# Gate products in quarters inside the attention rounds, negated scores, remainders on VectorE

### Which function is being tuned?

```python
h = rms_norm(x, g_attn_pre) * (1 + scale_a) + shift_a
proj = h @ w_in        # [q|k|v of neighbourhood attention, latents, gate logits g_na|g_mla (2 x 1024)]
o_na  = neighborhood_attention(q, k, v, bias)       # softmax over 256 keys
o_mla = mla_attention(latents ...)                  # softmax over 256 keys
gates = sigmoid(concat(g_na, g_mla) + b_gate)
merged = gates[:, :1024] * (o_na @ w_na_up) + gates[:, 1024:] * (o_mla @ w_mla_up)
x = x + gate_a * rms_norm(merged @ w_out, g_attn_post)
h = rms_norm(x, g_ffn_pre) * (1 + scale_f) + shift_f
y = moe(h)                                          # top 4 of 32 experts, D_FF 1024
x = x + gate_f * rms_norm(y, g_ffn_post)
# shift, scale, gate (six vectors of 1024) = silu(c) @ w_ada + b_ada
```

### What was edited?

The 48 gate products of a column block become four parts of 12, one in each round, between the scores and the product with v; each part is one half of the contraction for one tile. Gates get banks 4 and 5, scores and transposes banks 0 to 3. Scores are stored with their sign turned, the smallest one replaces the largest, and the exponential takes a scale of -1; the separate negation goes. VectorE makes the gate remainders. The four units of w_ada vector 2, its product and its drain stand ahead of the rounds; the other twelve units are spread over the rounds that end with no vector.

```diff
+    mod(2)
     job("dve", "s", 0)
     job("dve", "s", 1)
     for n in range(16):
         job("act", "pT", n)
         if n + 2 < 16:
             job("dve", "s", n + 2)
+        if n % 4 >= 2:
+            job("dve", "gate", n // 4, n % 4 - 2)
...
 ADA_LATE = (2, 4, 3, 5)
-MOD_AFTER = {4: 2, 8: 4, 12: 3, 15: 5}
+MOD_AFTER = {4: 4, 9: 3, 14: 5}
+ADA_AT = [n for n in range(14) if n not in MOD_AFTER]
+
+
+def ada_at(n):
+
+
+    if n not in ADA_AT:
+        return None
+    return 3 + ADA_AT.index(n) // 4, ADA_AT.index(n) % 4
...
+    units += [("ada", 2, u, "dve") for u in range(4)]
     units += [("uq", u, ("pe", ("uq", 1, 1))[u]) for u in range(2)] + [("ukv", 0, ("ukv", 1, 1))]
+    units.append(("gate", 0, 0, "pe"))
     for n in range(16):
-        units.append(("ada", ADA_LATE[n // 4], n % 4, "dve"))
-        if n % 4 == 2:
-            units += [("gate", n // 4, u, ("pe", ("gate", n // 4, 1))[u]) for u in range(2)]
+        if ada_at(n):
+            units.append(("ada", ADA_LATE[ada_at(n)[0] - 2], ada_at(n)[1], "dve"))
+        if n % 4 == 0:
+            units.append(("gate", n // 4, 1, ("gate", n // 4, 1)))
+        if n % 4 == 2 and n < 12:
+            units.append(("gate", n // 4 + 1, 0, "pe"))
...
+        elif key[0] == "gate":
+            bank = 4 + key[2]
         else:
-            bank, turn = turn % 6, turn + 1
+            attention = key[0] in ("s", "pT") or key in late_mods
+            bank, turn = turn % (4 if attention else 6), turn + 1
...
+            start_acc(2)
             for tt in range(TT):
...
-                    ins = act.activation(p_sb[:, n % 2, hh], s_sb[:, n % 2, hh], ACT.Exp,
-                                         bias=nmx[:, n % 2, hh:hh + 1], accum_out=lsum[:, 2 * n + hh:2 * n + hh + 1])
+                    ins = act.activation(p_sb[:, n % 2, hh], s_sb[:, n % 2, hh], ACT.Exp, scale=-1.0,
+                                         bias=least[:, n % 2, hh:hh + 1], accum_out=lsum[:, 2 * n + hh:2 * n + hh + 1])
                 ins.then_inc(exps, 1)
 
+            make_hi(act, "gate", 0, 0)
             softmax(0)
             softmax(1)
             for n in range(16):
@@ -872,8 +879,10 @@
                 act.activation(pT[:, n % 2], b[:].rearrange("p (c t) -> p c t", c=4), ACT.Copy).then_inc(out_act, 1)
                 if n + 2 < 16:
                     softmax(n + 2)
-                if n % 4 < 2:
-                    make_hi(act, "gate", n // 4, n % 4)
+                if n % 4 == 1:
+                    make_hi(act, "gate", n // 4, 1)
+                if n % 4 == 3 and n < 15:
+                    make_hi(act, "gate", n // 4 + 1, 0)
...
+            for u in range(4):
+                ada_unit(2, u)
             for tt in range(TT):
...
-                    ins = dve.scalar_tensor_tensor(s_sb[:, n % 2], b[:].rearrange("p (h k) -> p h k", h=2), NA_D ** -0.5,
-                                                   tab[:, 2 * hp:2 * hp + 2, j0:j0 + 4, :].rearrange("p h r c -> p h (r c)"), ALU.mult, ALU.add)
+                    ins = dve.scalar_tensor_tensor(s_sb[:, n % 2], b[:].rearrange("p (h k) -> p h k", h=2), -(NA_D ** -0.5),
+                                                   tab[:, 2 * hp:2 * hp + 2, j0:j0 + 4, :].rearrange("p h r c -> p h (r c)"), ALU.mult, ALU.subtract)
                 else:
-                    ins = dve.tensor_scalar(s_sb[:, n % 2], b[:].rearrange("p (h k) -> p h k", h=2), QK ** -0.5, None, ALU.mult)
+                    ins = dve.tensor_scalar(s_sb[:, n % 2], b[:].rearrange("p (h k) -> p h k", h=2), -(QK ** -0.5), None, ALU.mult)
                 ins.then_inc(out_dve, 1)
                 drained(dve, "s", n)
-                link(dve.tensor_reduce(mx[:, n % 2], s_sb[:, n % 2], AX, ALU.max))
-                dve.tensor_scalar(nmx[:, n % 2], mx[:, n % 2], -1.0, None, ALU.mult).then_inc(negmax, 1)
-
+                dve.tensor_reduce(least[:, n % 2], s_sb[:, n % 2], AX, ALU.min).then_inc(negmax, 1)
+
+            dve.wait_ge(gain_post_in, 16)
+            mod_drain(2)
+            make_lo(dve, "gate", 0, 0)
             scores(0)
             scores(1)
+            dve.wait_ge(bgate_in, 16 * TT)
             for n in range(16):
                 if n + 2 < 16:
                     scores(n + 2)
-                ada_unit(2 + n // 4, n % 4)
+                if n % 4 == 1:
+                    make_lo(dve, "gate", n // 4, 1)
+                if n % 4 == 3 and n < 15:
+                    make_lo(dve, "gate", n // 4 + 1, 0)
+                if ada_at(n):
+                    ada_unit(*ada_at(n))
+                if n % 4 >= 2:
+                    tt = n % 4 - 2
+                    b = take(dve, "dve", "gate", n // 4, tt)
+                    g = gates[:, tt, (n // 4) * BANK:(n // 4 + 1) * BANK]
+                    dve.tensor_tensor(g, b[:], g, ALU.add).then_inc(out_dve, 1)
...
-                if not whole[1]:
+                if not whole[1] and last_use:
                     last_product.then_inc(pe_used, 1)
...
+            def gate_part(n):
+
+
+                g, u, tt = n // 4, n % 4 // 2, n % 2
+                b = bank("gate", g, tt) if u else open_bank(pe, "gate", g, tt)
+                split_product(("gate", g, u), [b[:]], lambda nb, i, part, w: (h_parts[part][:, 4 * u + i, tt * P:(tt + 1) * P], w[:, i]),
+                              (u == 0, u == 1), tt == 1)
+
+            mod(2)
             scores(0)
             scores(1)
             for n in range(16):
@@ -1486,6 +1513,7 @@
                 ins.then_inc(full_f, 1)
                 if n + 2 < 16:
                     scores(n + 2)
+                gate_part(n)
                 drained(pe, "pT", n)
...
-                if n % 4 == 2:
-                    two_tiles(("gate", n // 4), [("gate", n // 4, t) for t in range(TT)])
```

More of the change, by code:

```diff
@@ L109, in front_jobs @@
             job("dve", "s", n + 2)
+        if n % 4 >= 2:
+            job("dve", "gate", n // 4, n % 4 - 2)
         if n % 4 == 3:
             job("dve", "o", n // 4)
-        if n % 4 == 2:
-            for tt in range(TT):
-                job("dve", "gate", n // 4, tt)
         if n in MOD_AFTER:
@@ L207, in build @@
     bank_last = {}
+    late_mods = [("mod", v, half) for v in MOD_AFTER.values() for half in range(2)]
     for key, eng in jobs:
@@ L235, in build @@
         st = tile("st", [P, 96])
-        mx = tile("mx", [P, 2, 2])
-        nmx = tile("nmx", [P, 2, 2])
+        least = tile("least", [P, 2, 2])
         lsum = tile("lsum", [P, 32])
@@ L337, in build @@
         acc_clear, turned_hi = sem("acc_clear"), sem("turned_hi")
-        front_hi, front_lo, front_lo_pool = sem("front_hi"), sem("front_lo"), sem("front_lo_pool")
+        front_hi, front_lo = sem("front_hi"), sem("front_lo")
         csig, sc_made, ms, var, rstd = (sem(n) for n in ("csig", "sc_made", "ms", "var", "rstd"))
@@ L435, in make_lo @@
             eng.tensor_tensor(lo_of(*name)[:, 0:n], unit_at(*name)[:, 0:n], hi_of(*name)[:, 0:n].bitcast(F32),
-                              ALU.subtract).then_inc(front_lo_pool if name[0] == "gate" else front_lo, 1)
+                              ALU.subtract).then_inc(front_lo, 1)
         def made_lo(eng, *name):
[L439 to L444, removed]
+            eng.wait_ge(front_lo, split_names.index(name) + 1)
         def filled(eng, *key):
@@ L660, in _ @@
                 pool.wait_ge(qrope, tt + 1)
-            for i in range(2, 6):
+            filled(pool, "hT", 0, 0)
+            pool.dma_start(gbc[:, 0, :], g_ffn_pre.to_broadcast([P, D])).then_inc(gain_pre_in, 16)
+            for i in range(3, 6):
                 start_acc(i)
[L663 to L670, removed]
+                if i == 3:
                     drained(pool, "mod", 2, 1)
                     pool.dma_start(gbc[:, 1, :], g_ffn_post.to_broadcast([P, D])).then_inc(gain_post_in, 16)
-            for u in range(2):
-                make_lo(pool, "gate", 3, u)
             filled(pool, "gate", 3, 1)
@@ L1140, in _ @@
                                       linv[:, 8 * a:8 * a + 8].unsqueeze(2).to_broadcast([P, 8, 64]), ALU.mult).then_inc(out_dve, 1)
[L1141 to L1147, removed]
                 if n in MOD_AFTER and MOD_AFTER[n] != 3:
@@ L1151, in _ @@
                     else:
-                        dve.wait_ge(gain_post_in, 16 if MOD_AFTER[n] == 2 else 32)
+                        dve.wait_ge(gain_post_in, 32)
                     mod_drain(MOD_AFTER[n])
@@ L1357, in _, with split_product @@
                     drained(pe, "hT", tt, q)
-            def split_product(name, banks, operands, whole):
+            def split_product(name, banks, operands, whole, last_use=True):
                 arrived(pe, *name)
```

### What did one profiled run look like?

The page is one execution under the profiler, slowest core; times in us unless marked ns, Lnnn a source line. Parts: engine busy times, 40 slices in busy tenths (PEclk is TensorE's granted clock), DMA queues, the critical chain, the costliest instruction groups (busy, mean ns, idle before and its releaser), DMA issues.

```text
span 1411.2 us, 17255 instructions
## 1 busy us (share of the span) xinstructions
PE 1241.5 (88%) x5940; PEld 604.4 (43%) x5941; DVE 535.7 (38%) x614; ACT 341.5 (24%) x487; POOL 212.1 (15%) x334
## 2 busy tenths in 40 slices
PE   0499877786779999999999999999898899999993
PEld 0287656565623434343434344334232343444431
DVE  3652677764512414232232324324233242212243
ACT  1232322353312212221212122222221222111222
POOL 4022332210311101110101111111120110100000
PEclk9699788898589999999999999999999999999997
DMA  9845455564469999999898999999999999998892
GB/s 271 322 124 179 143 195 198 183 227 162 184 274 412 421 416 403 379 423 421 355 421 340 366 370 423 421 422 421 422 422 422 422 421 422 422 383 304 343 392 76
DMA packets 77284, 470.13 MB, mean 333 GB/s; under 512 B 7968, under 2 KB 8112, under 8 KB 27584
## 3 DMA queue, kind: packets, MB, share of 16 engines
q1 hardware_dynamic: 74432, 460.10, 82.4%
q0 software_dynamic: 2816, 9.55, 2.1%
HBM read 466.99 MB, written 2.62 MB: 333 GB/s over the span
## 4 chain that ended last, share of the span: by engine, by line
PE 74%; DMA 14%; DVE 6%; ACT 3%; issue 2%; SPq 1%; ACTq 0%; DVEq 0%
PE bank L1617 31%; PE bank L1631 16%; DMA t_ring<-in_w 11%; PE bank L1375 10%; PE bank L1591 5%; DMA t_ring<-in_w_ada 3%; PE bank L1676 3%; PE bank L1646 1%; PE bank L1604 1%; DVE a_acc L1015 1%; PE bank L1495 1%; PE bank L1471 1%; ACT t_ring_lo L426 1%; SPq L553 1%; DVE t_nmx L1126 1%
## 5 line engine op out<-in xcount | busy, mean ns | idle before, releaser
L1617 PE MATMUL bank<-t_ring,a_tok 128*64 128x512 f32 x1216 | 275.2, 598 | 9.8 <-DMA t_ring<-in_w 9.8
L1631 PE MATMUL bank<-t_ring,a_uT 128*64 128x512 f32 x1152 | 257.8, 598 | 19.0 <-issue 10.2
L1617 PE MATMUL bank<-a_more_ring,a_tok 128*64 128x512 f32 x1152 | 259.7, 599 | 0.3
L1262 DVE SCALAR_TENSOR_TENSOR a_ys_lo<-bank,a_share,a_ys_hi 64x512 fp32r<-64x512 f32 x128 | 90.5, 746 | 227.4 <-ACT a_ys_hi L948 226.4
L964 ACT ACTIVATE a_lin<-bank 128x512 f32<-128x512 f32 x64 | 38.3, 598 | 528.5 <-PE bank L1617 523.1
L1617 PEld LDWEIGHTS bank<-t_ring,a_tok 128*64 128x64 f32 x1216 | 84.2, 137 | 184.4 <-issue 184.0
L1288 DVE TENSOR_SCALAR a_glu<-bank 128x512 f32<-128x512 f32 x64 | 41.8, 689 | 316.9 <-PE bank L1617 316.9
L1631 PEld LDWEIGHTS bank<-t_ring,a_uT 128*64 128x64 f32 x1152 | 81.0, 137 | 182.7 <-issue 182.7
L1617 PEld LDWEIGHTS bank<-a_more_ring,a_tok 128*64 128x64 f32 x1152 | 78.3, 137 | 153.0 <-issue 152.8
L948 ACT ACTIVATE a_ys_hi<-bank,a_share 64x512 fp32r<-64x512 f32 x128 | 80.5, 677 | 230.8 <-PE bank L1631 230.0
L752 POOL COPY a_pick<-a_which_e 128x1 f32 (+1 forms) x32 | 6.0, 188 | 638.6 <-PE bank L1617 638.5
(11 more groups left out here) (221 smaller groups left out, 1286.1 us busy)
## 6 DMA issues: line engine op xcount, KB each, us to landing
t_ring<-in_w SPq DMA_DIRECT2D x256, 1024.0 KB, 12.6
a_more_ring<-in_w SPq DMA_DIRECT2D x128, 1024.0 KB, 11.7
t_ring<-in_w_ada SPq DMA_DIRECT2D x24, 1024.0 KB, 5.2
t_ring<-in_w_in SPq DMA_DIRECT2D x14, 1024.0 KB, 5.9
t_ring<-in_w_out SPq DMA_DIRECT2D x4, 1024.0 KB, 4.9
a_gates<-in_b_gate POOLq DMA_DIRECT2D x2, 1024.0 KB, 26.0
t_ring<-in_w_na_up SPq DMA_DIRECT2D x2, 1024.0 KB, 4.9
t_ring<-in_w_mla_up SPq DMA_DIRECT2D x2, 1024.0 KB, 4.8
```

What stands on the lines that cost most here:

```text
L1262: dve.scalar_tensor_tensor(ys_lo[rows, g, part], ps[4 + g][rows, :], share[rows, g, part:part + 1], ys_hi[rows, g, part].bitcast(F32), ALU ...
L1617: ins = pe.matmul(ps[2 * g + c // 2][h * HALF:(h + 1) * HALF], tok[:, g, k, x], w[:, c * BANK:(c + 1) * BANK], start=False, stop=(k == KD ...
L1631: ins = pe.matmul(ps[4 + g][rows * HALF:(rows + 1) * HALF], uT[:, g, 2 * (blk // 2) + k, blk % 2], w[:, k, part * BANK:(part + 1) * BANK], ...
```

### How fast was the old version?

| what | value |
|---|---|
| time, median of 3 runs | 1418.7 us (1417.12 to 1419.14) |
| the profiled execution: time / span | 1413.01 us / 1411.2 us |
| TensorE busy over the span | 1241.5 us (88%) |
| VectorE busy | 535.7 us (38%) |
| ScalarE busy | 341.5 us (24%) |
| GpSimd busy | 212.1 us (15%) |
| mean DMA rate | 333 GB/s |

### Did it help?

Run time went down by 1.2%.

The kernel took 1400.3 us (median of 4 runs, 1398.7 to 1401.8) against 1417.9 us before (4 runs). The ratio is 0.988, with a 95% interval of 0.9858 to 0.9901: 1.2% faster, 17.6 us. The ratios leave out two executions far above the others of their kernel, one of the kernel before (1441.8 us) and one of the kernel with the w_ada units behind the copies (2301.0 us).

A forecast was written before the change was run, and what follows sets the result against it. The prediction took TensorE to bound the attention rounds: 30 us less there and 9 us more in front make 21 us less, near 1397.5 us, with 80% between 1386 and 1409 us.

The forecast's parts named there:

- TensorE bounds the rounds and has 29 us of waits to fill: Attention, 138 us: TensorE is the fullest engine, busy 109.0 us and idle 29 us; quarters of gate products fill its waits.
- The rounds become 30 us shorter, 108 us: Attention rounds: TensorE keeps 106 us at the old clock; 108 us in all, a higher clock paying for waits that stay.
- Remainders off GpSimd free VectorE of about 22 us of held negations: VectorE in attention: some 22 us of held stretches vanish, 18 us of remainders come, 10.4 us of w_ada leave; 99.4 becomes about 85.
- A little for the negation: VectorE in attention: the two-column negation, 3.58 us beside a GpSimd remainder, goes; the prediction gives it no separate gain in time.
- 9 us are added in front of the rounds: Ahead of attention: copies behind four w_ada units come 5 us later; vector 2's product, its drain and one remainder add 4 us.
- What follows only moves with the rounds: After about 285 us: the work behind attention is only shifted in time, with no change of its own.
- The way to the other side: Attention rounds: short waits keep the clock near 0.79, 106 us become some 145, kernel about 1435 us; slower by over 0.2%: 0.05.

### Why was the prediction right?

The forecast was 1397.5 us and a 21 us gain; measured were 1400.3 us and 17.6 us. The main cause of the gain is that TensorE's gate products, cut into quarters of 12 matmuls, fill the waits of every attention round. The quarters alone, put into the kernel before, took 1398.8 us (ratio 0.9875), and with the quarters alone undone the changed kernel took 1430.9 us, slower than the kernel before (1416.2 us in the same comparison): its rounds lasted 137.1 us again and began 11.4 us later.

- **TensorE bounds the rounds and has 29 us of waits to fill.** Right. It waited 26.5 us before its product with v for a copy of ScalarE, and 0.7 us after.
- **The rounds become 30 us shorter, 108 us.** Measured: 137.3 to 107.6 us. The terms were put together otherwise. The forecast took 106 us of busy time at the old clock, let a higher clock pay for the waits that stay, and came to 108 us. Measured were 96.3 us busy, at a mean granted clock of 0.92 instead of 0.79, and 11.3 us idle. Neither the higher clock nor the waits that stay had a size in the forecast; that they cancel to its 108 us is luck. Of the 29.7 us gained in the rounds 16.5 are less idle time, 11.3 the higher clock, and 1.9 a product moved ahead of them.
- **Remainders off GpSimd free VectorE of about 22 us of held negations, so that it falls under TensorE.** The hold was real and was sized well: sixteen negations were busy 25.3 us where 0.17 us each is 2.7. VectorE's busy time came out lower than forecast, 75 us against 85, in part because one of the eight remainders and vector 2's drain lay ahead of the rounds and the fold took all 25.3 us of the negations. The worth that the forecast gave to it is what failed. With the remainders back on GpSimd and the rest as changed the kernel took 1401.0 us, as fast as with them on VectorE, though the hold was still there (the w_ada sums of the rounds were busy 39.6 us instead of 30.7). With only the remainders moved to VectorE in the kernel before it took 1424.2 us, 0.66% slower than before, its rounds 147.3 us instead of 137.3. Busy time did fall there. But VectorE works in order and stood 23.7 us in front of the remainders for ScalarE's rounded halves, so that the scores and then the softmax came later, and TensorE's wait for the copy grew from 26.5 to 36.2 us. What removing the hold alone is worth in the kernel before was not measured; 10.4 us of it lay in the chain that ended last there, and 1.3 us with the quarters alone put in.
- **A little for the negation.** With the separate negation back the kernel took 1402.2 us and its rounds 110.0 us: 2 us, near the limit of what was measured.
- **9 us are added in front of the rounds.** In the traces it was 12.1 us. Of these, 1.7 us arose before 63 us, ahead of anything changed (transposes of h began at 64.4 instead of 62.8; with the change and the separate negation they began at 62.6, so this is no effect of the change). The copies behind the four w_ada units cost 4.7 us, as forecast (5). Vector 2, its drain and one remainder cost 3.2 us, forecast 4. Not in the forecast were 2.6 us: the idle time dropped TensorE to its lower level (granted clock 0.55 from 130 to 136 us), and 24 matmuls took 10.59 us instead of 7.98. With the four units put behind the copies instead, the 4.7 and the 2.6 us both went, the rounds began 7.7 us earlier, and the kernel took 1394.3 us, which the timed runs do not tell apart from 1400.3.
- **What follows only moves with the rounds.** Nearly: in the two traces the stretch behind the rounds took 1.9 us more and the experts 1.3 us more, and over the eight traces of this case the experts varied by 4.7 us (1019.6 to 1024.3) without regard to the changes.
- **The way to the other side, short waits that keep the clock low.** It did not come: the quarters raised the clock to 0.92. Its 145 us for the rounds did not follow either, as the 106 us were busy time at the mean clock of 0.79 already. With the products in blocks again it was 0.75, and the same matmuls were busy 113.1 us instead of 96.3.

The step that failed is thus the worth of freeing VectorE; it did no harm to the sum because the sum rested on TensorE's time. Vector 2 in front of the rounds, the negation and the remainders on VectorE together shorten the rounds by 10.5 us (118.1 us with the quarters alone, 107.6 us as changed) and begin them 7.5 us later, and the timed runs show no gain from them (ratio 0.9880 to the kernel before against 0.9875 with the quarters alone).

A small VectorE instruction was held until the end of a GpSimd one: in the kernel before a negation of two columns, begun at 158.7 us, ended with GpSimd's remainder at 161.2 us, and with the quarters alone another took 4.30 us beside a remainder of 4.49 us. The Trainium skill, "SBUF — State Buffer", section "SBUF: two separate sides", states that the port pair that the two engines share is an exclusive lock and not a split of bandwidth, so that the one that comes second is blocked for the whole instruction of the first. Both traces agree.

### What carries over to other kernels?

Where a chain of small steps over several engines leaves TensorE short waits in every round, cut independent matmuls into pieces of about that wait and put one into each round just ahead of the instruction that waits; it gains the wait, and the clock besides. Judge a move to another engine by what the instruction will wait for in that engine's order and by what stands behind it, not by its busy time: here a hold of VectorE inside the rounds cost nothing that the timed runs could tell once TensorE's waits were filled, and a wait put in front of the scores lengthened the rounds by 10.0 us where they were not. Work moved ahead of a stage belongs into idle time that the target engine has there, behind what TensorE needs next.

### What did the runs show of the hardware?

- The clock pays a second time for waits. In the same 16 rounds with nearly the same matmuls TensorE was busy 109.5, 96.3, 113.1 and 101.0 us at mean granted clocks of 0.79, 0.92, 0.75 and 0.90 (before, after, the quarters undone, the quarters alone).
- Idle time of 5.15 to 5.47 us in front of 24 matmuls made them take 9.95 to 10.93 us instead of the 7.98 us behind 0.77 us of idle time, in four traces each.
- A VectorE instruction on two columns, 0.17 us by itself, took up to 4.30 us beside a GpSimd operation of 4.49 us on two inputs. With that instruction folded away and the remainders on GpSimd, pairs of VectorE's w_ada sums took up to 4.88 us instead of 2.60. In the kernel before, a negation at 187.08 took 0.76 us beside a GpSimd memset that ran from 186.87 for 0.95 us: both ended within 0.02 us. Meanwhile VectorE's scores and reductions kept their 0.69 us beside the same remainders (157.23 and 157.96 against a remainder from 156.63 to 161.15).
